# Triangular inverse of the RWKV chunks: 32x32 block transposes on VectorE in place of one TensorE product per doubling level

## What was changed

The start no longer multiplies XT by an identity on TensorE to get XX (with ScalarE's copy out of PSUM): VectorE transposes XT into XX. In levels 0 to 3 TensorE makes only X T1; VectorE puts it under its mask into XX, and then transposes XX into XT with `e.transpose`, which transposes each 32x32 block where it stands. Up to level 3 every filled block lies within a 32x32 block on the diagonal. The last level makes only the transposed product, as before. VectorE now waits for its own masked copy (`settled`) before the transpose and before it returns the PSUM bank; TensorE waits for `turned` before a product that uses XT.

```diff
@@ TensorE, first_inverse
-                a, b = left_bank(u), right_bank(u)
-                e.wait_ge(S("xt0_ready"), 1)
-                e.sem_inc(S("xt0_ready"), -1)
-                take(a)
-                for x, h, g, c, r, p in blocks(tiles):
-                    at = a * 512 + g * CHUNK
-                    ins = e.matmul(PS[r, at:at + CHUNK], XT[u][r, g, :], CST[r, C_I64:C_I64 + CHUNK], start=True, stop=True)
-                ins.then_inc(S("chain_for_scalar"), 1)
+                b = right_bank(u)
                 take(b)
...
@@ TensorE, level_left
                 for u, tiles in units(j):
                     a = left_bank(u)
-                    returned(a)
                     if s == 0:
+                        e.wait_ge(S("turned"), 1)
+                        e.sem_inc(S("turned"), -1)
+                    else:
                         returned(right_bank(u))
                     take(a)
...
@@ TensorE, level_right
-                    if s > 0:
+                    if s == 0:
                         returned(b)
+                    else:
+                        e.wait_ge(S("turned"), 1)
+                        e.sem_inc(S("turned"), -1)
                     returned(a)
-                    if s < LEVELS - 1:
-                        take(a)
-                        for x, h, g, c, r, p in blocks(tiles):
-                            at = a * 512 + g * CHUNK
-                            ins = e.matmul(PS[r, at:at + CHUNK], XT[u][r, g, :], T1[u][r, g, :], start=True, stop=True)
-                        ins.then_inc(S("chain_for_vector"), 1)
                     take(b)
                     for x, h, g, c, r, p in blocks(tiles):
                         at = b * 512 + g * CHUNK
-                        ins = e.matmul(PS[r, at:at + CHUNK], T1[u][r, g, :], XT[u][r, g, :], start=True, stop=True)
+                        left, right = (XT, T1) if s < LEVELS - 1 else (T1, XT)
+                        ins = e.matmul(PS[r, at:at + CHUNK], left[u][r, g, :], right[u][r, g, :], start=True, stop=True)
                     ins.then_inc(S("chain_for_vector"), 1)
@@ ScalarE, first_inverse
-                copy(XX[u][:, 0:2 * tiles, :], bank(a, 0, tiles * P).rearrange("p (g t) -> p g t", t=CHUNK)).then_inc(S(f"bank{a}"), 1)
-                from_psum("chain_for_scalar")
...
@@ VectorE
+            def turned(dst, src, n):
+
+                return e.transpose(dst[:, 0:n, :], src[:, 0:n, :])
+
             def first_inverse(j, u, tiles):
 
                 wait_for("xti_ready")
                 n = 2 * tiles
-                e.copy_predicated(XT[u][:, 0:n, :], bits(C_TWO).unsqueeze(1).broadcast_to([P, n, CHUNK]), masked_part(j, 0, u)[:, 0:n, :]).then_inc(S("xt0_ready"), 1)
+                settled(e.copy_predicated(XT[u][:, 0:n, :], bits(C_TWO).unsqueeze(1).broadcast_to([P, n, CHUNK]), masked_part(j, 0, u)[:, 0:n, :]))
+                turned(XX[u], XT[u], n).then_inc(S("turned"), 1)
 
             def level(j, s):
 
                 at = C_LV + s * 2 * CHUNK
                 for u, tiles in units(j):
-                    n = 2 * tiles
-                    for k, (x, m) in enumerate(((XX[u], at + CHUNK), (XT[u], at))):
-                        if k == 1 or s < LEVELS - 1:
-                            b = (left_bank, right_bank)[k](u)
-                            wait_for("chain_for_vector")
-                            e.copy_predicated(x[:, 0:n, :], bits(m).unsqueeze(1).broadcast_to([P, n, CHUNK]),
-                                              bank(b, 0, n * CHUNK).rearrange("p (g t) -> p g t", t=CHUNK)).then_inc(S(f"bank{b}"), 1)
+                    n, b = 2 * tiles, right_bank(u)
+                    x, m = (XX[u], at + CHUNK) if s < LEVELS - 1 else (XT[u], at)
+                    wait_for("chain_for_vector")
+                    settled(e.copy_predicated(x[:, 0:n, :], bits(m).unsqueeze(1).broadcast_to([P, n, CHUNK]),
+                                              bank(b, 0, n * CHUNK).rearrange("p (g t) -> p g t", t=CHUNK)))
+                    give(e, f"bank{b}")
+                    if s < LEVELS - 1:
+                        turned(XT[u], XX[u], n).then_inc(S("turned"), 1)
```

## The computation

```python
def rwkv_step(S, inp):
    r_t, w_t, k_t, v_t, kk_t, b_t = inp
    sa = jnp.einsum('bhvk,bhk->bhv', S, -kk_t)
    S = S * w_t[:, :, None, :] + sa[..., None] * b_t[:, :, None, :] + v_t[..., None] * k_t[:, :, None, :]
    return S, jnp.einsum('bhvk,bhk->bhv', S, r_t)
```

## Baseline

| what | value |
|---|---|
| median of 3 runs | 3893.13 us |
| lowest, highest | 3891.42, 3903.47 us |
| profiled execution: its own time, its span | 3900.95 us, 3899.1 us |
| mean granted TensorE clock | 0.941 |
| TensorE (PE) busy | 3522.6 us, 90% |
| VectorE (DVE) busy | 1769.8 us, 45% |
| ScalarE (ACT) busy | 1297.6 us, 33% |
| layer 0, 660 to 713 us (the inverse of `pair(2)`): PE, DVE busy | 50.01, 39.64 us of 53.00 |
| layer 0, 742 to 786 us (the inverse of `pair(3)`): PE, DVE busy | 41.81, 20.88 us of 44.00 |

### Profiler output for the unedited kernel

How to read it: one execution, slowest core, us unless ns; L and a number is a source line. 1 busy time by engine, 2 the same in 40 slices (tenths; PEclk the granted TensorE clock), 3 DMA queues, 4 the chain that set the end, 5 groups by cost and what they waited for, 6 DMA issues and landing times. The chain is left out here.

```text
span 3899.1 us, 84157 instructions
## 1 busy us (share of the span) xinstructions
PE 3522.6 (90%) x32590; PEld 3256.5 (84%) x32590; DVE 1769.8 (45%) x2675; ACT 1297.6 (33%) x2505; POOL 201.8 (5%) x258
## 2 busy tenths in 40 slices
PE   6998799988979999999889988998789799999996
PEld 5988477777869999999879875777688699999995
DVE  3264465535563333433442645564355634333335
ACT  3344444333552111111333444442335411111113
POOL 0121000000000000000201210000100000000002
PEclk9999698989999999999989987999899899999998
DMA  2222300137621111111122322001475111111111
GB/s 89 74 88 93 95 22 27 75 112 247 218 76 44 43 46 46 45 46 43 48 70 65 94 98 73 27 27 75 156 252 184 55 49 48 44 43 48 48 43 56
DMA packets 244033, 305.28 MB, mean 78 GB/s; under 512 B 27769, under 2 KB 197233, under 8 KB 242833
## 3 DMA queue, kind: packets, MB, share of 16 engines
q1 hardware_dynamic: 224656, 229.93, 18.6%
q0 software_dynamic: 19072, 71.14, 5.0%
HBM read 228.91 MB, written 65.63 MB: 76 GB/s over the span
## 5 line engine op out<-in xcount | busy, mean ns | idle before, releaser
L816 PE MATMUL PS<-HH,WH 128*128 128x352 f32 (+2 forms) x3536 | 1170.2, 331 | 53.9 <-PEq L800 53.9
L816 PE MATMUL PS<-HH,WL 128*128 128x352 f32 (+2 forms) x3536 | 1147.3, 324 | 0.0
L816 PE MATMUL PS<-HL,WH 128*128 128x352 f32 (+2 forms) x3536 | 1145.9, 324 | 0.0
L816 PEld LDWEIGHTS PS<-HH,WH 128*128 128x128 f32 x3536 | 675.6, 191 | 70.9 <-issue 67.1
L816 PEld LDWEIGHTS PS<-HH,WL 128*128 128x128 f32 x3536 | 675.0, 191 | 2.1 <-issue 0.6
L816 PEld LDWEIGHTS PS<-HL,WH 128*128 128x128 f32 x3536 | 673.1, 190 | 0.0
L2392 DVE TENSOR_TENSOR WL<-WRAW,WH 128x1024 fp32r<-128x1024 f32 x192 | 235.2, 1225 | 661.5 <-DVEq L2391 661.4
L1585 ACT CAST WH<-WRAW 128x1024 fp32r<-128x1024 f32 x220 | 230.6, 1049 | 663.6 <-ACTq L1594 605.4
L1555 PE MATMUL PS<-GH,WH 128*128 128x352 f32 x1056 | 340.3, 322 | 0.0
L1555 PE MATMUL PS<-GH,WL 128*128 128x352 f32 x1056 | 339.7, 322 | 0.0
L1555 PE MATMUL PS<-GL,WH 128*128 128x352 f32 x1056 | 339.7, 322 | 0.0
(11 more groups left out here) (336 smaller groups left out, 4932.2 us busy)
## 6 DMA issues: line engine op xcount, KB each, us to landing
WRAW<-in_w_gate_up SPq DMA_DIRECT2D x88, 512.0 KB, 3.8
W<-split_dram SPq DMA_DIRECT2D x48, 512.0 KB, 4.5
WRAW<-in_w_down SPq DMA_DIRECT2D x44, 512.0 KB, 3.4
WH<-split_dram SPq DMA_DIRECT2D x40, 512.0 KB, 3.8
WL<-split_dram SPq DMA_DIRECT2D x40, 512.0 KB, 4.6
WRAW<-in_w_in SPq DMA_DIRECT2D x38, 512.0 KB, 3.8
split_dram<-WH POOLq DMA_DIRECT2D x28, 512.0 KB, 5.3
split_dram<-WL POOLq DMA_DIRECT2D x28, 512.0 KB, 6.0
```

The source lines that it names most:

```text
L816: ins = e.matmul(out, lhs(k, wp), rhs(k, xp), start=first, stop=(k == n - 1 and xp == 1))
```

## A guess before measuring

TensorE's nearly full queue in the levels was taken as the bound, with VectorE's chain limiting the gain. Per layer 3 + 5 + 1 = 9 us, 18 us in two layers, gave 3875 us; 3856 to 3894 us in 8 of 10.

## Timing with the edit

The kernel needs nearly the same time, 0.34% more.

| | median us | runs | mean granted clock of the runs |
|---|---|---|---|
| before | 3893.85 | 8 | 0.9440 (27 runs beside the first experiments) |
| changed | 3910.47 | 8 | 0.9325 |

The ratio is 1.0034, 95% interval 1.002 to 1.0049: slower by a third of a per cent, where 3875 us was forecast.

A forecast was written before the change was run, and what follows sets the result against it.

The forecast's parts named there:

- 1 us gained in each of pairs 0 to 2: Inverses of pairs 0 to 2: TensorE's earlier arrival, less waits on VectorE, saves 1 us per pair in each layer.
- 5 us in pair 3: Pair 3, which prepares nothing ahead: earlier first left product and shorter levels save 5 us per layer.
- 1 us in the sample pair: Sample pair's inverse: 1 us saved per layer, given without a derivation.
- the clock that it took as given: Whole kernel: the prediction never mentions the granted clock and gives no term for a change in it.
- A ceiling of 99.0 us: Removed TensorE products, levels 0 to 3 and start: 78.5 + 20.5 us busy in both layers, ceiling 2.5%; a fifth expected.
- A transpose costs about as much as a masked copy, 0.7 us: VectorE: each transpose replaces a masked copy of the same tile (0.73 us), about 0.7 us, with a wait before it.
- The rival with a transpose of 1.4 us: VectorE: transposes at twice the copy's price, ten per pair, give about 3915 us; no own chance, slower overall 0.13.
- The start's two transposes were to vanish in VectorE's idle time ahead of level 0: Start, pairs 0 to 2: two transposes, some 1.8 us with waits, eat most of VectorE's first idle gap.
- where 2 was forecast: Level 2 in pairs 0 to 2: TensorE arrives some 2 us earlier.
- where about 1 us was forecast: Level 3 in pairs 0 to 2: about 1 us goes back to VectorE's waits.
- where about 1 us a level was forecast: Pair 3: a level lasts about 5.2 us instead of 6.2; VectorE's work after level 1 takes some back.
- Nothing outside the stages: Program outside the inverses: the prediction gives it no term, so no change in time.

The follow-up runs named there:

- the first experiments: Follow-up runs of altered kernels, not listed singly; the kernel before, run beside them 27 times, had mean granted clock 0.9440.

## Looking back

### Why the prediction was wrong

The main cause of the measured outcome is that VectorE's side of the change costs time and TensorE's side returns none. With as many unused products put back behind the levels, and VectorE as changed, the kernel took 3912.28 us where the kernel before took 3897.24 on the same chip: so the new order on VectorE costs 15 us with TensorE's level work as large as before. Leaving those products out, which is the changed kernel, gave 3910.47 us, no gain that these runs resolve; inside the ten inverse stages of the profiled executions it is 6.1 us (451.4 to 445.3), which the whole does not show. The products put back stand behind the one that VectorE waits for; what the removed ones cost in their own place was not measured. About half of the loss comes with the start: VectorE's transpose in place of TensorE's product with the identity, made alone, was slower than the kernel before by 8.0 us (3903.73 against 3895.70).

The transposes behind the levels took 23 us: with them alone left out the kernel took 3887.47 us. But each stands where a masked copy of the same price stood (0.71 us for 0.73), so VectorE got no lighter by the exchange, and what is new in its queue are the two transposes at the start and the waits for its own copies. How the loss of the levels divides among these waits was not measured.

What goes with the products that are left out is the granted clock. Its mean over the runs is 0.9440 in the kernel before, 0.9325 in the changed one, and 0.9416 with the unused products put back. In the profiled executions the ten inverse stages spent 35.5 us at 1.2 GHz before, 95.0 us after and 39.2 us with the products back, while TensorE was idle in them for 29.2, 79.1 and 49.3 us; and of 99.0 us of removed TensorE time only 46.7 us left the busy total. The Trainium skill (TensorE: Matmul & The Clock Gate, Part 1: The HAM clock gate) states that a gate sets TensorE's clock by how busy it has lately been; the three clocks agree.

How much the clock took: the changed kernel's own eight runs go from 3896.70 us at 0.936 to 3917.83 us at 0.929, 3 us for 0.001, and a line through 27 runs of the kernel before gives 2.2 us. By that the fall of 0.0115 is worth some 25 to 35 us, an estimate, and at an unchanged clock the change would have gained some 10 to 20 us, beside the 18 us forecast. That share is argued and not shown: no run holds the clock still, and part of TensorE's work in the levels also hides behind VectorE's chain, which would equally make it free.

Step by step. The forecast added up 1 us gained in each of pairs 0 to 2, 5 us in pair 3 and 1 us in the sample pair, twice, and put everything else at nothing; two of its steps failed, the term of pairs 0 to 2 and the clock that it took as given.

- *A ceiling of 99.0 us, the removed products' busy time, at the clock as it was.* The products left, but their 99 us are no ceiling of a gain while the clock falls with the work. The forecast took the clock as given, at 0.941, without a reason; the runs had 0.9325.
- *A transpose costs about as much as a masked copy, 0.7 us.* Right: 0.71 us, and 0.24 us of waiting ahead of it. The rival with a transpose of 1.4 us did not happen; the kernel ended near that rival's 3915 us all the same, for another reason. The Trainium skill (VectorE: DVE Perf Modes, The three transpose paths) states that this transpose works on 32x32 blocks only and gives 311 ns for 128x128 in bf16; the trace has 0.71 us for 128x512 in float32.
- *1 us gained in each of pairs 0 to 2.* Wrong: their six stages changed by +2.05, +0.07, +1.12, +0.81, +0.33 and +0.08 us. In pair 1 of layer 0 it can be followed. The start's two transposes were to vanish in VectorE's idle time ahead of level 0, but that idle time only fell from 2.08 to 1.78 us, and level 0 came 1.4 us later behind the first copy. Level 2 came 1.5 us earlier than before, where 2 was forecast. Level 3 then took 0.68 us more (3.25 instead of 2.57), where about 1 us was forecast. The last level, which the forecast left out, took 0.75 us more, as each of its copies is now waited for; together with level 3 that uses up the whole gain. The start is late because its transposes stand ahead of the step that empties a bank which TensorE's next product needs: TensorE's wait grew from 0.92 to 2.50 us. But this wait is not the cause of the loss: with that step moved ahead of the transposes it vanished, and the kernel took 3908.91 us.
- *5 us in pair 3.* Near in size, 2.45 us and 6.11 us in the two layers, but partly by luck. Level 0 came 1.9 and 5.1 us earlier behind the first copy, and only 0.7 and 1.1 us more were gained from there to the last level, where about 1 us a level was forecast. In layer 0 the first left product came 3.5 us after VectorE's first copy instead of 5.2, 1.7 us sooner where 3 was forecast.
- *1 us gained in the sample pair.* Wrong: 1.2 and 1.3 us longer, with 4.2 and 7.6 us more at 1.2 GHz.
- *Nothing outside the stages.* The rest of the program, whose instructions are unchanged, took 15.9 us more in the profiled executions, 6.0 of it between the stages; with the unused products put back it took as long as before (3452.2 and 3452.1 us, against 3468.0). These are single executions, and the parts scatter from one kernel's execution to the next (244.5 to 291.5 us between the stages over nine kernels); how much of it the change caused stays open.

So all ten inverse stages together gained 1.6 us where 18 were forecast.

What stays open: filling the longest waits with unused products shortened the stages of a profiled execution from 445.3 to 430.4 us and cut their time at 1.2 GHz from 95.0 to 45.7 us, close to the 35.5 of the kernel before, and still the kernel took 3909.06 us. Where the time goes when a stage is made denser, between the stages or into the products added, is not settled.

### What to carry to other kernels

Taking products off a nearly full TensorE is worth their busy time only if the granted clock stays: compare the clock of the stage, and the busy time of the products that remain, before and after. Price what was taken off by putting it back unused: here that cost nothing that the runs resolve, and what was left against the kernel before, 15 us, is the price of the other engine's new order. Price what another engine takes on by leaving it out, and set against it what it was relieved of: here 23 us of transposes stood where copies of the same price had stood. A new instruction in an in-order queue also delays every buffer that is given back behind it.

### What was not expected of the hardware

The lower clock came in with less work and not only with the waits for VectorE's transposes: with these left out, and TensorE's work as small as in the changed kernel, the clock was 0.9351, with 65.0 us of TensorE idle and 83.4 us at 1.2 GHz in the ten stages; with the work put back and the transposes kept it was 0.9416, with 49.3 and 39.2 us. And the same instructions between two inverse stages ran in 31.2 us in one place and in 41.0 us in another of the same execution of the kernel before, the second with 20.5 us at 1.2 GHz.
